# Another order for VectorE in the HGRN stage of a 27,412-instruction block: evacuations and weight sums of the seven products among gathers, exponents and decays

## The chip, the core and the metric

The program runs on one NeuronCore of a Trainium2 chip. The metric is the device time of one execution in microseconds; the lower the better. Engines are called by their names: TensorE (PE in the profile; PEld is its weight load), VectorE (DVE), ScalarE (ACT), GpSimd (POOL), and SyncE's queue, which issues the loads (SP). All data are f32.

## The reference, cut to what matters

Two models are run one after the other; the first has two layers, and each begins with one wide projection, three mixers that read it, and a gated sum of them. The change concerns the second mixer, HGRN2, and three slices of the projection (`q_lat`, `hg_i`, `hg_g`) that are computed in the same stretch.

```python
h = rmsnorm(x, norm_mix[l])
(u_ssm, q_lat, kv_lat, k_rope, hg_q, hg_f, hg_i, hg_g, gate_logits) = split(h @ w_in[l])

def hgrn2_mixer(q, f_logit, i_in, g, lb, g_norm, w_o):        # 4 heads, chunks of 64 of 256 tokens
    f = lb + (1 - lb) * sigmoid(f_logit);  log_f = log(f);  k = 1 - f
    def chunk_step(state, chunk):
        q_n, k_n, v_n, lf_n = chunk                            # q_n = silu(q)
        b = cumsum(lf_n)
        decay = where(causal, exp(b[t] - b[s]), 0)
        attn = einsum('bhtd,bhsd,bhtsd->bhts', q_n, k_n, decay)
        o_n = attn @ v_n + (q_n * exp(b)) @ state
        state = exp(b_last) * state + (k_n * exp(b_last - b)).T @ v_n
        return state, o_n
    o = rmsnorm(scan(chunk_step), g_norm) * silu(g)
    return o @ w_o
```

## The kernel before

**Levels.** The kernel has no state and no loop over chunks: the decayed attention of all 256 tokens is made in levels. For a block size m (128, 64, 32, 16, 8, 4, 2, 1, the list `HG_STEPS` on line 730) VectorE makes differences of the cumulated logarithms to the block's middle (`exponents`, lines 2099 and 2100), ScalarE turns them into exponentials (`decays`, line 1683), VectorE multiplies keys and queries by them (`decay`, lines 2110 and 2111), TensorE multiplies the two (`level_job`: lines 1288, 1292 and 1300), and VectorE collects the result from PSUM under a mask (`gather`: lines 2121, 2124/2125, 2129). There is one more level, "0", the diagonal, which needs no decay. Level number n uses buffers n % 2, so that exponents n+1 are made ahead of decay n; decay n also waits until level n-2 has been multiplied.

**Seven products.** Each of the three slices of the projection (`ql`, `hi`, `hg`, 512 columns each) is a product of a 2x2 block matrix of weights with one of tokens, made with seven block products instead of eight. TensorE makes them in four jobs, each with a PSUM bank of its own: `PRODUCTS = {"a": (1, 2), "b": (6, 5), "c": (7, 4), "d": (3,)}` (line 757). Products 5, 6, 7 and 3 need sums of weight quarters, numbers 0, 1, 2 and 3, which VectorE makes (`mix_early_weights`, line 2149), and products 5, 6, 7 and 4 need differences of tokens (`mix_early_tokens`, line 2139), made once for all three slices. The quarters lie in the weight ring where SyncE's queue loads them; sum 0 goes to SCR (to vx for `hi`), sum 1 to uT, sum 2 stays in the ring, and sum 3 overwrites sum 0, so it is made only when job b is done. VectorE brings the products together when it evacuates a job (`early_store`: job a L2162 or L2160, job b L2172, L2173 and sum 3, job c L2162/L2178/L2162, job d L2162; L2160 stands for L2162 in `hi`); ScalarE first copies half of job a (L1716). In the trace a product on TensorE is known by what it reads: for `ql` and `hg` (line 1260) jobs a are `hT,ring`, product 6 `G,uT`, 5 `G,SCR`, 7 `vm,ring`, 4 `craw,ring`, 3 `hT,SCR`; `hi` has line 1255.

**Order.** Each engine runs its own list, written out by hand, and they meet at semaphores. TensorE's list (line 733) is

```python
HG_VISITS = [(("kvl",), ("128", "0")), (("ql a", "ql b", "ql c", "ql d"), ("64", "32")),
             (("krope", "hi a", "hi b"), ("16", "8")), (("hi c", "hi d", "hg a", "hg b"), ("4", "2")),
             (("hg c", "hg d", "u0"), ("1",))]
```

in which the first of each pair are products and the second levels. Jobs take six PSUM banks in turn, so a job also waits until the job six places ahead of it has been evacuated. TensorE counts the weight sums in one semaphore in the order `ql` 0 to 3, `hi` 0 to 3, `hg` 0 to 3; level number n waits for decay n, that is, level "32" for decay 2, "16" for decay 3, "8" for decay 4, "4" for decay 5 and "2" for decay 6. VectorE's list is the loop over n from 0 to 7 at line 2187. The stage runs once in each layer: from 62 to 128 us in the first, from 657 to 727 us in the second.

Of the kernel before, what the change touches and what calls it, by code (L numbers as in the profile page):

```python
# [927 lines left out]
def first_block_layer(nc, block, layer, a, m, sems, books):  # L928
# [6 lines left out]
    sig, next_sig = sems["named"][layer], sems["named"][layer + 1]  # L935
# [62 lines left out]
    hg, uT, ql, kv, krope, kx, vx, vm = (m[n] for n in ("hg", "uT", "ql", "kv", "krope", "kx", "vx", "vm"))  # L998
# [36 lines left out]
    def early_quarters(eng, key):  # L1035


        split = "p k (m g n) -> p k g m n" if key == "hi" else "p k (g m n) -> p k g m n"
        w = [ring.arrived(eng, f"{key}.{h}").rearrange(split, g=2, m=2) for h in range(2)]
        return [[w[half][:, :, :, m_, :] for half in range(2)] for m_ in range(2)]  # L1040

    def early_sums(eng, key):


        first = vx[:, :, :].rearrange("p t n -> p (t n)") if key == "hi" else SCR[:, 3072:4096]
        first, second = (x.rearrange("p (k g n) -> p k g n", g=2, n=P) for x in (
            first, uT.rearrange("p k t -> p (k t)")))
        return [first, second, early_quarters(eng, key)[1][0], first]
# [47 lines left out]
    for c in range(MLA_H // 2):  # L1096
        def strip(h, width, c=c):
            at = width * ((2 * c + h) % (P // width))
            return slice(at, at + width)
# [4 lines left out]
                    lambda h, n, c=c, strip=strip: kN[strip(h, NOPE), c, 0:n]),  # L1104
                   (lambda h, t, c=c, strip=strip: qR[strip(h, ROPE), c // 2, t * P:(t + 1) * P],
                    lambda h, n, strip=strip: krope[strip(h, ROPE), 0:n])],
# [785 lines left out]
    def _(dve):  # L1892
# [221 lines left out]
        def gather(level):  # L2114

            name = f"level {level}"
            b = jobs.full(dve, name)
            if level == "128":  # L2120
                jobs.release(V.tensor_copy(A0[:, :, P:S], b.rearrange("p (h t) -> p h t", t=P)), name)
            elif level == "64":
                b = b[:, 0:HG_H * HALF].rearrange("p (h t) -> p h t", t=HALF)
                V.tensor_copy(A0[0:HALF, :, HALF:P], b[0:HALF])
                jobs.release(V.tensor_copy(A1[0:HALF, :, HALF:P], b[HALF:P]), name)
            else:
                li = LEVELS.index(int(level)) - 1 if level != "0" else len(LEVELS) - 1
                mask = m["levels"][:, li * HALF:(li + 1) * HALF].unsqueeze(1).broadcast_to([P, HG_H * TT, HALF])
                jobs.release(V.copy_predicated(near.rearrange("p h t n -> p (h t) n"), mask,
                                               b.rearrange("p (n c) -> p n c", c=HALF)), name)  # L2130
                jobs.evacuated(dve, name)
# [10 lines left out]
        def mix_early_weights(key, which):  # L2142


            q, made = early_quarters(dve, key), early_sums(dve, key)
            for i in which:
                x, y, op = ((q[1][0], q[1][1], ALU.add), (made[0], q[0][0], ALU.subtract),
                            (q[0][0], q[1][0], ALU.subtract), (q[0][1], made[1], ALU.subtract))[i]
                link(V.tensor_tensor(made[i], x, y, op))
                dve.sem_inc(sig["weights_mixed"], 1)  # L2150

        def early_store(name):


            key, job = name.split()
            u = EARLY.index(key)

            def put(m_, n, x, y):
                if key == "hi":
                    return V.tensor_tensor(hv[:, n, S * m_:S * m_ + S], x, y, ALU.add)  # L2160
                made = ql if key == "ql" else hg.rearrange("p (h t) -> p h t", t=S)
                return V.tensor_tensor(made.rearrange("p (g m) (n t) -> p g m n t", m=2, n=2)[:, :, m_, n, :],  # L2162
                                       x.rearrange("p (g t) -> p g t", g=2), y.rearrange("p (g t) -> p g t", g=2),
                                       ALU.add)

            b = jobs.full(dve, name)
            first, second = b[:, 0:S], b[:, S:2 * S]
            if job == "a":
                dve.wait_ge(sig["parts_copied"], u + 1)
                jobs.release(put(0, 0, early_one, second), name)  # L2170
            elif job == "b":
                link(V.tensor_tensor(early_two, early_one, first, ALU.add))  # L2172
                jobs.release(V.tensor_tensor(early_four, early_two, second, ALU.add), name)  # L2173
                mix_early_weights(key, (3,))
                jobs.evacuated(dve, name)
            elif job == "c":
                put(1, 1, early_four, first)
                link(V.tensor_tensor(early_one, early_two, first, ALU.add))  # L2178
                jobs.release(put(1, 0, early_one, second), name)
            else:  # L2180
                jobs.release(put(0, 1, early_four, first), name)
                for x in "acd":
                    jobs.evacuated(dve, f"{key} {x}")
                dve.sem_inc(sig["units_made"], 1)

        exponents(0)
        for n in range(len(HG_STEPS)):
            if n + 1 < len(HG_STEPS):
                exponents(n + 1)
            if n == 6:  # L2190
                if layer == 0:
                    dve.wait_ge(sig["rope_tables"], 1)
                early_store("hg a")
            decay(n)
            if n == 1:
                dve.wait_ge(sig["normed"], KT)
                mix_early_tokens((0, 1))
                jobs.full(dve, "cT im")
                mix_early_weights("ql", (0, 1))
                dve.wait_ge(sig["c_made"], 2)  # L2200
                mix_early_tokens((2, 3))
                mix_early_weights("ql", (2,))
            if n == 2:
                early_store("ql a")
                early_store("ql b")
                mix_early_weights("hi", (0,))
                early_store("ql c")
                early_store("ql d")
                mix_early_weights("hi", (1,))
            if n == 4:  # L2210
                early_store("hi b")
            if n == 6:
                early_store("hg b")
                dve.wait_ge(sig["latents_squared"], 1)
                V.tensor_tensor(ql_sq[:, 0:2, :], ql_sq[:, 0:2, :], ql_sq[:, 2:4, :], ALU.add)
                V.tensor_tensor(kv_sq[:, 0, :], kv_sq[:, 0, :], kv_sq[:, 1, :], ALU.add).then_inc(
                    sig["latents_squared"], 1)
            if n >= 1:
                gather(HG_STEPS[n - 1])
            if n == 1:  # L2220
                dve.wait_ge(sig["attn_cleared"], 2)
                gather("0")
            if n == 2:
                whole_turns(0)
            if n == 3:
                early_store("hi a")
                mix_early_weights("hi", (2,))
            if n == 5:
                early_store("hi c")
                early_store("hi d")  # L2230
                mix_early_weights("hg", (0, 1, 2))
            if n == 6:
                early_store("hg c")
            if n == 7:
                early_store("hg d")
                refine("square latents", 2, [(slice(0, S), rstd[:, 0:S], QR),
                                             (slice(S, 2 * S), rstd[:, S:2 * S], KVR)], ojobs)
                norm("qn", ql, ql, 4, sig["latents_normed"])
                norm("kvn", kv, kv, 2, sig["latents_normed"], rstd[:, S:2 * S])
# [142 lines left out]
        b = jobs.full(dve, "krope swap")  # L2382
# [29 lines left out]
        for c in range(4):  # L2412
# [5 lines left out]
            b = jobs.full(dve, f"glu out{c}")  # L2418
# [5 lines left out]
            for n, name in ((2, f"hgrn out{c}"), (1, f"mla out{c}")):  # L2424
                b = jobs.full(dve, name)
# [15 lines left out]
        for u in range(MIX_UNITS):  # L2441
# [7 lines left out]
            b = jobs.full(dve, f"M{u} a")  # L2449
            link(add_mix(0, 0, gate_one))  # L2450
            jobs.release(add_mix(0, 0, b[:, S:2 * S]), f"M{u} a")
            b = jobs.full(dve, f"M{u} b")
# [7 lines left out]
            b = jobs.full(dve, f"M{u} c")  # L2460
# [7 lines left out]
            b = jobs.full(dve, f"M{u} d")  # L2468
# [72 lines left out]
        for u in range(FF_STEPS):  # L2541
            dve.wait_ge(sig["parts_copied"], UNITS_AHEAD + u + 1)
            b = jobs.full(dve, f"a{u}")
            jobs.release(V.tensor_tensor(whole[:, :, 0, 0, :], by_two(one), by_two(b[:, S:2 * S]), ALU.add), f"a{u}")
            b = jobs.full(dve, f"b{u}")
# [7 lines left out]
            b = jobs.full(dve, f"c{u}")  # L2553
# [10 lines left out]
            b = jobs.full(dve, f"d{u}")  # L2564
# [17 lines left out]
        for u in range(FF_STEPS, FF_STEPS + DOWN_STEPS):  # L2582
# [8 lines left out]
            b = jobs.full(dve, f"a{u}")  # L2591
            link(add(x[0][0], one[:, 0:P]))
            jobs.release(add(x[0][0], b[:, S:S + P]), f"a{u}")
            b = jobs.full(dve, f"b{u}")
# [8 lines left out]
            b = jobs.full(dve, f"c{u}")  # L2603
# [5 lines left out]
            if u == FF_STEPS + 1:  # L2609
# [3 lines left out]
                else:  # L2613
                    b = jobs.full(dve, "next params")
# [7 lines left out]
            b = jobs.full(dve, f"d{u}")  # L2622
# [1111 lines left out]
```

## Time and profile before

| what | us |
|---|---|
| median of 3 runs (lowest, highest) | 1553.63 (1552.65, 1555.0) |
| the profiled execution, its own time | 1556.37 |
| its span in the trace | 1554.6 |
| TensorE busy | 1530.2 |
| VectorE busy | 985.9 |
| ScalarE busy | 444.1 |

The profiled execution's time is 1.8 us over its span, and 2.7 us over the median. Times in the trace count from the span's start. A row of a timeline gives start, duration, engine, line, operation, output and inputs by the program's names, the count of instructions that were merged and, in brackets, how long the engine had been idle and what released it; DVEq is VectorE's instruction queue, where a semaphore is raised after an instruction. Instructions of VectorE overlap at their ends, so a row's start plus its duration can lie up to 0.1 us after the next row's start.

### The profile page before, as it was taken

To read this page: it belongs to the slowest core of one execution; us is meant where nothing else is said; L and a number is where in the kernel's file an instruction comes from. 1 tells how busy PE (TensorE), PEld (TensorE's weight loads), DVE (VectorE), ACT (ScalarE), POOL (GpSimd) and SP (SyncE) were. 2 spreads that over 40 slices of the span, in tenths; PEclk is the share of its full clock that TensorE was granted. 3 is DMA by queue.
4 is the path that set the end of the run, shared out by engine and by line. 5 is a ranking of instruction groups with operands and counts; after the bars stand their busy time and mean duration, and the time that the engine had idled before them with its cause. 6 is when DMAs were issued, how large, how long until landed. Compare 5 with 4: busy or idle time off the path is not lost.

```text
span 1554.6 us, 27412 instructions
## 1 busy us (share of the span) xinstructions
PE 1530.2 (98%) x11071; PEld 1354.2 (87%) x11071; DVE 985.9 (63%) x1868; ACT 444.1 (29%) x940; POOL 12.4 (1%) x26
## 2 busy tenths in 40 slices
PE   8999999999999999999999999999999999999998
PEld 7988869898899999888878899799999787678887
DVE  5788886454667774488897353567775565435662
ACT  5334424013100001333423201300001356524441
POOL 1000000000000000100000000000000000000000
PEclk9999999999999999999999999999999999999999
DMA  8443453362565444433343442474454745463320
GB/s 281 176 163 109 149 151 110 118 206 84 169 237 163 160 172 161 139 133 123 135 137 109 158 139 84 163 271 163 157 165 168 246 157 217 168 228 121 136 108 28
DMA packets 172383, 243.37 MB, mean 157 GB/s; under 512 B 16830, under 2 KB 95332, under 8 KB 172260
## 3 DMA queue, kind: packets, MB, share of 16 engines
q1 hardware_dynamic: 170372, 237.96, 44.7%
q10 hardware_dynamic: 1888, 3.67, 0.7%
q8 instruction: 90, 1.47, 0.4%
q14 instruction: 33, 0.27, 0.1%
HBM read 240.56 MB, written 1.05 MB: 155 GB/s over the span
## 4 chain that ended last, share of the span: by engine, by line
PE 92%; DVE 5%; issue 1%; ACT 1%; DMA 0%; SPq 0%; DVEq 0%; POOL 0%; ACTq 0%
PE psum L628 35%; PE psum L1580 27%; PE psum L1460 7%; PE psum L2966 3%; PE psum L639 2%; PE psum L1260 2%; PE psum L444 2%; PE psum L3058 2%; PE psum L427 2%; PE psum L460 1%; PE psum L1389 1%; PE psum L3066 1%; PE psum L662 1%; PE psum L1361 1%; PE psum L1346 1%
## 5 line engine op out<-in xcount | busy, mean ns | idle before, releaser
L628 PE MATMUL psum<-hT,ring 128*128 128x256 f32 x1680 | 370.7, 380 | 0.6 <-DVE hT L1911 0.4
L628 PEld LDWEIGHTS psum<-hT,ring 128*128 128x128 f32 x1680 | 316.6, 190 | 48.4 <-issue 6.6
L628 PE MATMUL psum<-uT,ring 128*128 128x256 f32 x384 | 84.9, 380 | 0.0
L1580 PE MATMUL psum<-hT,ring 128*128 128x128 f32 x704 | 82.4, 275 | 1.0 <-issue 1.0
L628 PEld LDWEIGHTS psum<-uT,ring 128*128 128x128 f32 x384 | 72.6, 190 | 10.4 <-DVE uT L1123 0.6
L1580 PEld LDWEIGHTS psum<-hT,ring 128*128 128x128 f32 x704 | 80.4, 192 | 1.5 <-issue 1.5
L1864 ACT ACTIVATE SCR<-SCR 128x512 f32<-128x512 f32 x22 | 13.9, 630 | 219.2 <-DVEq L2567 219.2
L509 DVE TENSOR_TENSOR psum<-psum,const 128x512 f32<-128x512 f32 (+3 forms) x40 | 22.0, 569 | 65.8 <-PE psum L444 65.0
L490 ACT ACTIVATE SCR<-psum,stats 128x128 f32<-128x128 f32 (+2 forms) x128 | 49.9, 407 | 21.8 <-DVE stats L523 21.7
L1580 PE MATMUL psum<-G,ring 128*128 128x128 f32 x400 | 47.8, 276 | 0.0
L1859 ACT ACTIVATE SCR<-psum 128x256 f32<-128x256 f32 (+1 forms) x30 | 10.7, 356 | 128.6 <-PE psum L1580 128.6
L476 ACT ACTIVATE SCR<-psum 128x512 f32<-128x512 f32 (+2 forms) x60 | 26.3, 496 | 71.9 <-PE psum L460 71.9
L1580 PEld LDWEIGHTS psum<-G,ring 128*128 128x128 f32 x400 | 46.1, 192 | 0.1
L2966 PE MATMUL psum<-memT,ring 128*128 128x256 f32 x192 | 43.8, 388 | 0.0
L1580 PE MATMUL psum<-vx,kx 128*128 128x128 f32 x352 | 42.9, 275 | 0.0
L1580 PE MATMUL psum<-vx,hg 128*128 128x128 f32 x352 | 42.9, 275 | 0.0
L1580 PE MATMUL psum<-uT,ql 128*128 128x128 f32 x352 | 42.9, 275 | 0.0
L1580 PE MATMUL psum<-uT,ring 128*128 128x128 f32 x352 | 42.9, 275 | 0.0
L1580 PE MATMUL psum<-hT,vm 128*128 128x128 f32 x352 | 42.9, 275 | 0.0
L1610 ACT ACTIVATE G<-psum 128x512 f32<-128x512 f32 x24 | 14.3, 598 | 96.0 <-PE psum L628 96.0
L2966 PEld LDWEIGHTS psum<-memT,ring 128*128 128x128 f32 x192 | 37.0, 196 | 5.2 <-issue 0.2
L1580 PEld LDWEIGHTS psum<-vx,kx 128*128 128x128 f32 x352 | 41.1, 192 | 0.0
(607 smaller groups left out, 2961.8 us busy)
## 6 DMA issues: line engine op xcount, KB each, us to landing
ring<-in_w_in SPq DMA_DIRECT2D x46, 1024.0 KB, 7.0
ring<-in_ffn_w_gate_up SPq DMA_DIRECT2D x88, 512.0 KB, 5.7
ring<-in_w_ada SPq DMA_DIRECT2D x24, 1024.0 KB, 8.9
ring<-in_ffn_w_down SPq DMA_DIRECT2D x16, 1024.0 KB, 6.2
ring<-in_w_in_odd SPq DMA_DIRECT2D x16, 1024.0 KB, 7.5
ring<-in_w_in_even SPq DMA_DIRECT2D x10, 1024.0 KB, 7.0
ring<-in_x_w_kv SPq DMA_DIRECT2D x8, 1024.0 KB, 6.0
ring<-in_ssm_w_glu SPq DMA_DIRECT2D x8, 1024.0 KB, 6.0
```

Of the source, the lines that this page charges most:

```text
L427: ins = nc.tensor.matmul(self.obank[64 * h:64 * h + 64, s * P:S], v[h], self.column(j, s)[0:n, h, :], start=first and s == 0, stop=last an ...
L444: ins = nc.tensor.matmul(banks[i][h][:, t * S:t * S + n], q(h, t), k(h, n), start=at == t == 0, stop=at == last and t == TT - 1)
L476: ins = nc.scalar.activation(self.column(j, s)[0:n], b[0:n, 0:width].rearrange("p (h t) -> p h t", h=2), ACT.Copy)
L490: ins = nc.scalar.activation(self.row(i, h, t, n), b[:, t * S:t * S + n], ACT.Exp, bias=self.stat(i, 1)[:, h, t:t + 1], accum_out=self.sta ...
L509: ins = nc.vector.tensor_tensor(pick(view), pick(view), mask[:, heads], ALU.add)
L628: ins = nc.tensor.matmul(b[0:width, n * S:n * S + S], w[k // 4][:, k % 4, c0[n]:c0[n] + width], tile(k), start=k == 0, stop=k == kt - 1)
L639: ins = nc.tensor.matmul(b[:, n * S:n * S + width], src[:, k, t * P:(t + 1) * P], w[k // 4][:, k % 4, c0:c0 + width], start=k == 0, stop=k ...
L1260: ins = nc.tensor.matmul(b[:, at:at + P], weights[:, k, g, :], tokens, start=k == 0, stop=k == 3)
L1460: ins = nc.tensor.matmul(b[:, at:at + P], weights, tokens, start=k == 0, stop=k == 3)
L1580: ins = nc.tensor.matmul(banks[job][:, at:at + P], left, right, start=first, stop=last)
L2966: ins = nc.tensor.matmul(b[:, n * S:n * S + S], w[k // 4][:, k % 4, c0:c0 + P], z[:, k, :], start=n == 0 and k == 0, stop=n == 1 and k == ...
L3058: ins = nc.tensor.matmul(b[:, S * i:S * i + S], tokens, weights, start=k == 0, stop=k == 3)
```

## The change

Only VectorE's list changes, in both layers alike; the instructions are the same, and no other engine's list is touched.

```diff
         exponents(0)
         for n in range(len(HG_STEPS)):
+            if n == 2:
+                early_store("ql a")
+                early_store("ql b")
+                gather("128")
+                dve.wait_ge(sig["attn_cleared"], 2)
+                gather("0")
+            if n == 5:
+                mix_early_weights("hg", (0, 1))
             if n + 1 < len(HG_STEPS):
                 exponents(n + 1)
...
             if n == 2:
-                early_store("ql a")
-                early_store("ql b")
                 mix_early_weights("hi", (0,))
                 early_store("ql c")
                 early_store("ql d")
                 mix_early_weights("hi", (1,))
             if n == 4:
+                early_store("hi a")
+                mix_early_weights("hi", (2,))
                 early_store("hi b")
...
-            if n >= 1:
+            if n >= 2:
                 gather(HG_STEPS[n - 1])
-            if n == 1:
-                dve.wait_ge(sig["attn_cleared"], 2)
-                gather("0")
             if n == 2:
                 whole_turns(0)
-            if n == 3:
-                early_store("hi a")
-                mix_early_weights("hi", (2,))
             if n == 5:
                 early_store("hi c")
                 early_store("hi d")
-                mix_early_weights("hg", (0, 1, 2))
+                mix_early_weights("hg", (2,))
```

The first place on VectorE is after the sums of `ql`: the evacuations of jobs a and b and sum 3 go ahead of gathers "128" and "0", exponents 3 and decay 2. The piece of the difference begins with sum 2 of `ql` (`ring<-ring`) and ends in exponents 3.

```order
 L2149 TENSOR_TENSOR ring<-ring 128x8x128
+L2162 TENSOR_TENSOR ql<-SCR,psum 128x2x128
+L2172 TENSOR_TENSOR SCR<-SCR,psum 128x256
+L2173 TENSOR_TENSOR braw<-SCR,psum 128x256
+L2149 TENSOR_TENSOR SCR<-ring,uT 128x1024
 L2121 COPY SCR<-psum 128x4x128
 L2129 COPY_PREDICATED SCR<-levels,psum 128x512
```

The four added rows stood behind decay 2 (the L2110 and L2111 of 128x16x32) before, ahead of sum 0 of `hi`.

The second place is between level "32" and level "8": the evacuation of `hi` a (L2160) and sum 2 of `hi` (`ring<-ring 128x4x256`) go behind exponents 5 (L2099, L2100 of 128x128x4) and decay 4 (L2110, L2111 of 128x64x8).

```order
 L2129 COPY_PREDICATED SCR<-levels,psum 128x512
-L2160 TENSOR_TENSOR SCR<-SCR,psum 128x256
-L2149 TENSOR_TENSOR ring<-ring 128x4x256
 L2099 TENSOR_TENSOR G<-G 128x128x4
 L2100 TENSOR_TENSOR G<-G 128x128x4
 L2110 TENSOR_TENSOR QK<-G 128x64x8
 L2111 TENSOR_TENSOR QK<-G 128x64x8
+L2160 TENSOR_TENSOR SCR<-SCR,psum 128x256
+L2149 TENSOR_TENSOR ring<-ring 128x4x256
 L2172 TENSOR_TENSOR SCR<-SCR,psum 128x256
```

Decay 4 now has two instructions fewer ahead of it, and product 7 of `hi`, which reads sum 2, waits for decay 4 as well.

The third place is after gather "16" (L2129): sums 0 and 1 of `hg` go ahead of exponents 6 (128x256x2) and decay 5.

```order
 L2129 COPY_PREDICATED SCR<-levels,psum 128x512
+L2149 TENSOR_TENSOR SCR<-ring 128x1024
+L2149 TENSOR_TENSOR uT<-SCR,ring 128x1024
 L2099 TENSOR_TENSOR G<-G 128x256x2
 L2100 TENSOR_TENSOR G<-G 128x256x2
```

These two rows stood ahead of sum 2 of `hg` before, behind gather "8" and the evacuations of `hi` c and d.

## Rows read from the trace of the kernel before

**Rows 1.** Waits of TensorE, whole span: us in total, times, longest.

```profile
PE psum L1260 <- DVEq L2150: 4.4, 3, 2.4
PE psum L1300 <- DVEq L2112: 2.4, 2, 1.4
PE psum L1580 <- issue: 1.0, 2, 0.5
```

**Rows 2.** Timeline of TensorE, first layer.

```profile
76.86 1.95 PE L1260 MATMUL psum<-G,SCR 128*128 128x128 f32 x16
...
82.22 1.95 PE L1260 MATMUL psum<-hT,SCR 128*128 128x128 f32 x16
...
84.61 1.10 PE L1300 MATMUL psum<-QK 128*64 128x64 f32 x32
...
93.75 1.15 PE L1300 MATMUL psum<-QK 128*64 128x64 f32 x32
96.34 1.15 PE L1300 MATMUL psum<-QK 128*64 128x64 f32 x32 [1.44 <-DVEq L2112]
...
107.43 2.02 PE L1260 MATMUL psum<-G,uT 128*128 128x128 f32 x16 [0.99 <-DVEq L2150]
...
111.17 2.08 PE L1300 MATMUL psum<-QK 128*64 128x64 f32 x64
```

**Rows 3.** Timeline of TensorE, second layer.

```profile
672.11 1.95 PE L1260 MATMUL psum<-G,SCR 128*128 128x128 f32 x16
...
680.04 3.34 PE L1260 MATMUL psum<-hT,SCR 128*128 128x128 f32 x16 [2.41 <-DVEq L2150]
...
695.33 1.15 PE L1300 MATMUL psum<-QK 128*64 128x64 f32 x32 [0.95 <-DVEq L2112]
...
710.17 2.08 PE L1300 MATMUL psum<-QK 128*64 128x64 f32 x64
```

**Rows 4.** Timeline of VectorE, first layer.

```profile
67.22 1.23 DVE L2149 TENSOR_TENSOR ring<-ring 128x1024 f32<-128x1024 f32 x1 [0.33 <-DVE craw L2139]
...
78.84 0.42 DVE L2172 TENSOR_TENSOR SCR<-SCR,psum 128x256 f32<-128x256 f32 x1 [2.25 <-PE psum L1260]
...
81.19 1.22 DVE L2149 TENSOR_TENSOR vx<-ring 128x1024 f32<-128x1024 f32 x1 [0.34 <-DVE SCR L2149]
...
84.20 0.42 DVE L2162 TENSOR_TENSOR ql<-braw,psum 128x256 f32<-128x256 f32 x1 [0.43 <-PE psum L1260]
...
91.71 0.42 DVE L2160 TENSOR_TENSOR SCR<-SCR,psum 128x256 f32<-128x256 f32 x1
...
93.64 0.69 DVE L2099 TENSOR_TENSOR G<-G 128x512 f32<-128x512 f32 x1
...
95.45 0.69 DVE L2111 TENSOR_TENSOR QK<-G 128x512 f32<-128x512 f32 x1
...
110.89 0.68 DVE L2111 TENSOR_TENSOR QK<-G 128x512 f32<-128x512 f32 x1
```

**Rows 5.** Timeline of VectorE, second layer.

```profile
673.41 0.69 DVE L2121 COPY SCR<-psum 128x512 f32<-128x512 f32 x1
...
676.60 0.68 DVE L2111 TENSOR_TENSOR QK<-G 128x512 f32<-128x512 f32 x1
...
677.83 0.41 DVE L2172 TENSOR_TENSOR SCR<-SCR,psum 128x256 f32<-128x256 f32 x1
...
683.41 0.42 DVE L2162 TENSOR_TENSOR ql<-braw,psum 128x256 f32<-128x256 f32 x1 [0.67 <-PE psum L1260]
...
709.89 0.68 DVE L2111 TENSOR_TENSOR QK<-G 128x512 f32<-128x512 f32 x1
```

**Rows 6.** Timeline of ScalarE, first layer.

```profile
89.63 1.06 ACT L1683 ACTIVATE G<-G 128x1024 f32<-128x1024 f32 x1 [13.03 <-DVE G L2100]
```

**Rows 7.** Stretches: us, busy (instructions) by engine, granted clock, DMA share, GB/s.

```profile
680.60:683.60 3.00, 3.00 (x20) 2.78 (x20) 2.15 (x5) 0.00 (x0) 0.00 (x0) 0.50 0.00 0
675.00:680.00 5.00, 2.63 (x24) 2.44 (x22) 4.58 (x8) 1.06 (x1) 0.00 (x0) 1.00 0.00 0
```

## The prediction

> **What bounds the kernel now.** I read the waits of TensorE first, since it is busy for 1530.2 of 1554.6 us: whatever is to be won is idle time of TensorE, and whatever it is made to wait for is lost. Of this stage the list has two lines, the products (4.4 us in three waits) and the levels (2.4 us in two), and both wait for VectorE; the largest entry of products elsewhere is 1.0 us [rows 1]. The two timelines of TensorE then show where. In the first layer it waits 1.44 us before level "8" (at 96.34) and 0.99 us before product 6 of `hg` (107.43), 2.43 us in all [rows 2]. In the second it waits 2.41 us before product 3 of `ql` (680.04) and 0.95 us before level "8" [rows 3], and of the three waits for sums the third is what 4.4 leaves, 1.0 us [rows 1 to 3]; 4.36 us in all. Last I read VectorE's own idle time, which says whether it could have come sooner. In the first layer it waits 2.25 us for job b of `ql` (78.84) and then only 0.43 us, for job d (84.20), until decay 6 ends at 110.89 + 0.68 = 111.57 [rows 4]. In the second it runs through job b at 677.83 without a wait, waits 0.67 us at 683.41, and ends decay 6 at 709.89 + 0.68 = 710.57 [rows 5]. So from job b on VectorE is the bound of this stretch in both layers: it gives about 32 us of work with half a us of idle time, and TensorE's waits are where that work is late.
>
> **What the change removes.** In the second layer sum 3 comes earlier. Product 5 starts at 672.11 [rows 3]; in the first layer VectorE took job b 78.84 - 76.86 = 1.98 us after that product's start [rows 2, 4], so here it takes it at 674.09 instead of 677.83 [rows 5]. Sum 3 follows 2.0 us later (80.85 - 78.84 in the first layer, 80.85 being 81.19 less the 0.34 of idle time [rows 4]), at 676.1, and TensorE, ready at 680.04 - 2.41 = 677.63, doesn't wait. With that wait goes the low clock behind it: product 3 took 3.34 us where its like in the first layer took 1.95 [rows 2, 3], and the granted clock was 0.50 from 680.6 to 683.6 [rows 7], the lower of the two levels (1.2 GHz). That is 2.4 + 1.4 = 3.8 us at this place. In the first layer there is nothing to remove here: sum 3 ended at 80.85 and product 3 ran from 82.22 unheld [rows 2, 4].
>
> **What it adds.** Gathers "128" and "0", exponents 3 and decay 2 are now behind job b. Unheld they take 676.60 + 0.68 - 673.41 = 3.87 us [rows 5]. In the first layer VectorE ended its sums at 67.22 + 1.23 = 68.45 and did this block while it had to wait for job b anyway [rows 4]; now it idles from 68.45 to 78.84, but for one evacuation of 0.42 us, and begins the block after 80.85. Nothing covers it any more, and all that is queued behind it on VectorE (`hi` 0 and 1, gather "64", every later decay) is late by it. What is late next is TensorE's level "32", which needs decay 2: 80.85 + 0.20 + 3.87 = 84.9, and 0.20 until TensorE goes on (95.45 + 0.69 = 96.14 to the start at 96.34 [rows 2, 4]), 85.1 instead of 84.61. ScalarE's exponential of level "16" is late too, but takes 1.06 us and has stood idle for 13.03 us before the next one [rows 6], so it holds nobody.
>
> **The other two moves.** The evacuation of `hi` a and sum 2 of `hi` give 93.64 - 91.71 = 1.93 us back to decay 4 [rows 4], and then level "8" comes at 96.34 + 4.07 - 0.43 - 1.93 = 98.05 in the first layer: 4.07 is how much later `hi` 0 starts (80.85 + 0.20 + 3.87 + 0.33 = 85.25 against 81.19, with one hand-over between instructions as ahead of 67.22, 0.33 [rows 4], and one that I put at 0.20, between none and that), and 0.43 the wait for job d that falls away. Product 7 of `hi` then waits for sum 2: 97.85 + 0.2 + 1.8 (the 1.93 less a hand-over) + 0.2 = 100.05 against TensorE's 98.05 + 1.15 = 99.2, 0.85 us. Sums 0 and 1 of `hg` go ahead of decay 5 and are there long before product 6 needs them; that wait of 0.99 us goes, but the two sums only change places with other work that decay 6 needs as well. Their weights have landed by then: no load ran from 675 to 680 us [rows 7]. No move adds an instruction; SyncE's queue waits for TensorE as before, and loads that are issued some 3 us later are asked for much later still.
>
> **The sum** is made at decay 6, the last that TensorE meets VectorE at closely; after it TensorE runs on. First layer: VectorE needed 111.57 - 78.84 = 32.73 us from job b on; less 0.43, plus 3.87, plus hand-overs. There are two more than before, one around the block and one at `hi` a; each costs between nothing and the longest that the rows show, 0.34, so 0 to 0.7 us, and I take 0.3, nearer the middle. That is 36.5 us, decay 6 at 115.3 and level "2" at 115.5. Before, it was the second half of the pair at 111.17: 111.17 + 1.04 = 112.2 [rows 2]. **+3.3 us.** Second layer: 710.57 - 677.83 = 32.74, less 0.67, plus 3.87 and 0.3, makes 36.2; from 674.09 decay 6 ends at 710.3, level "2" at 710.5, where before it was at 710.17 + 1.04 = 711.2 [rows 3]. **-0.7 us.** Together +2.6: what the second layer wins at product 3 it pays back at levels "32" and "8", and the first pays without having won. Hand-overs between their bounds give +2.0 to +3.4. On the profiled execution this is 1556.37 + 2.6 = 1559.0; that execution is 2.7 us over the median of the runs, and I put the sum on the median: 1556.2.
>
> The Trainium skill (Perfetto Trace Analysis, Optimization Strategy) says to find the gaps of the contended engine, see which semaphore each waits for, and make that dependency start sooner. By that alone the five waits and the low clock would go, 2.43 + 4.36 + 1.4 = 8.2 us; the sum above differs because VectorE has no idle time from which to make them sooner.
>
> **Rivals.** *The clock falls again.* TensorE now waits some 2.3 us before level "8" (ready at 93.75 + 1.15 + 0.8 = 95.7, with 0.5 us for level "32" and an estimated 0.3 for level "16", whose decay is 3.6 us late) and 1.7 us before level "2" (ready at 98.05 + 0.85 + (107.43 - 0.99 - 96.34) + (112.2 - 107.43) = 113.8). A wait of 2.41 us was followed by the low clock, one of 1.44 by level matmuls of the same 1.15 us as elsewhere [rows 2, 3]. If it falls after the first, its 1.5 us (3 us at half speed) lie within the 1.7 us that TensorE would wait anyway: no price. If it falls after the second, they count: 1557.7 for one layer, 1559.2 for both. 1.7 is nearer to 1.44 than to 2.41: chance 0.15. The Trainium skill (TensorE: Matmul & The Clock Gate, What's actually happening) has the clock follow how busy TensorE has been, with these two levels, which the stretch at 680.6 bears out.
>
> *The waits go and do not come back*: the other side. It would take VectorE less than 36.4 us from job b to decay 6, by more than 1.3 us in each layer, for the sum to be a gain; with all five waits gone 1553.6 - 8.2 = 1545.4. Against it speak the 0.43 and 0.67 us that VectorE idled there. Chance 0.07.
>
> *The first layer's loss is taken up later*, where TensorE waits for something else: the change then does nothing that can be measured, 1552.6 to 1554.6. But TensorE's other waits for engines are small, and it would have to lose 3 us of them. Chance 0.13, for this and for whatever else cancels.
>
> **How the numbers follow.** The forecast has 0.65. Its own range is 1555.6 to 1557.7: the bounds of the hand-overs, and 0.7 us more where the executions before ran without the low clock at product 3 (VectorE then had no 0.67 us to wait at job d). This measurement can tell about 0.2%, 3.1 us, from no change. About a third of the forecast's chance (0.22) lies above that, with the 2.35 us between the lowest and the highest of the three runs, and nearly all of the clock's (0.14); with 0.02 of the third rival, which could cancel the other way, slower has 0.38. Faster has the second rival and 0.01 of the third, 0.08; the rest, 0.54, is no change. The range goes from 1551.6, the third rival less a us of scatter, to 1560.0, both clock falls and the same scatter; the second rival and the worst of the rest stay outside.
>
> **What would show it.** Right: no wait before product 3 in the second layer, at full clock; the wait before product 6 of `hg` gone in both; new waits before levels "32" (0.5 us), "8" (over 2 us), product 7 of `hi` and "2" (1.5 us or more); VectorE idle for most of 68 to 79 us in the first layer, and without a wait from job b to decay 6; the stage's end 3.3 us later in the first layer and, against that, 0.7 us earlier in the second. Wrong: a VectorE that reaches decay 6 before 112.0 us in the first layer, TensorE waits of under 1 us at level "2", or a low clock behind level "2".

## The result

The changed kernel takes 1557.61 us (median of 18 runs, 1556.32 to 1560.19) where the kernel before, run beside it, takes 1554.70: 2.9 us more, a ratio of 1.0018 with a 95% interval of 1.0011 to 1.0025. One of the 18 executions of the kernel before took 3933.04 us; without it their median is 1554.45, and the difference is 3.2 us. The forecast was 1556.2 us, 2.6 us more than before, in a range of 1551.6 to 1560.0; 1.1 of the 1.4 us that it lies too low come from the kernel before, for which it took the 1553.63 of three runs.

TensorE's list of waits has turned round: the levels now wait 5.8 us in five waits, and the waits for sums are nearly gone. The columns are the total in us, the number of waits and the longest.

```profile
PE psum L1300 <- DVEq L2112: 5.8, 5, 2.3
...
PE psum L1255 <- DVEq L2150: 0.5, 1, 0.5
...
PE psum L1260 <- DVEq L2150: 0.3, 1, 0.3
```

Before, it was 4.4 us for sums and 2.4 us for levels [rows 1]. The timeline of TensorE shows where the waits are now, in the first layer (up to 115.19) and in the second (673.70 to 713.24); the last two rows are landmarks for further down.

```profile
85.16 1.15 PE L1300 MATMUL psum<-QK 128*64 128x64 f32 x32 [0.35 <-DVEq L2112]
...
97.97 1.30 PE L1300 MATMUL psum<-QK 128*64 128x64 f32 x32 [2.27 <-DVEq L2112]
99.74 3.19 PE L1255 MATMUL psum<-ring,vm 128*128 128x256 f32 x8 [0.46 <-DVEq L2150]
...
113.45 1.15 PE L1300 MATMUL psum<-QK 128*64 128x64 f32 x32
115.19 1.15 PE L1300 MATMUL psum<-QK 128*64 128x64 f32 x32 [0.58 <-DVEq L2112]
...
673.70 2.02 PE L1260 MATMUL psum<-G,uT 128*128 128x128 f32 x16 [0.29 <-DVEq L2150]
...
680.92 1.95 PE L1260 MATMUL psum<-hT,SCR 128*128 128x128 f32 x16
...
683.83 1.15 PE L1300 MATMUL psum<-QK 128*64 128x64 f32 x32 [0.35 <-DVEq L2112]
...
696.64 1.98 PE L1300 MATMUL psum<-QK 128*64 128x64 f32 x32 [2.27 <-DVEq L2112]
698.55 3.78 PE L1255 MATMUL psum<-ring,vm 128*128 128x256 f32 x8
702.12 2.31 PE L1255 MATMUL psum<-ring,craw 128*128 128x256 f32 x8
...
713.24 2.09 PE L1300 MATMUL psum<-QK 128*64 128x64 f32 x64
...
731.17 7.17 PE L628 MATMUL psum<-hT,ring 128*128 128x256 f32 x32
...
1347.52 1.92 PE L662 MATMUL psum<-ring,c_wide 128*32 128x512 f32 x16
```

Product 3 of `ql` in the second layer (680.92) runs without a wait and at full speed, 1.95 us where it took 3.34 behind a wait of 2.41 [rows 3]. Level "32" waits in both layers (85.16 and 683.83, 0.35 us each), level "8" in both (97.97 and 696.64, 2.27 us each), level "2" in the first (115.19, 0.58 us). The timeline of VectorE, the first four rows from the first layer:

```profile
75.78 0.42 DVE L2162 TENSOR_TENSOR ql<-SCR,psum 128x256 f32<-128x256 f32 x1 [7.31 <-ACT SCR L1716]
78.87 0.42 DVE L2172 TENSOR_TENSOR SCR<-SCR,psum 128x256 f32<-128x256 f32 x1 [2.67 <-PE psum L1260]
...
81.10 0.69 DVE L2121 COPY SCR<-psum 128x512 f32<-128x512 f32 x1 [0.21 <-DVE SCR L2149]
...
114.30 0.69 DVE L2111 TENSOR_TENSOR QK<-G 128x512 f32<-128x512 f32 x1
...
669.01 0.69 DVE L2139 TENSOR_TENSOR G<-hT 128x512 f32<-128x512 f32 x1 [0.50 <-DVE QK L2111]
...
677.54 0.42 DVE L2172 TENSOR_TENSOR SCR<-SCR,psum 128x256 f32<-128x256 f32 x1 [0.19 <-PE psum L1260]
...
712.95 0.69 DVE L2111 TENSOR_TENSOR QK<-G 128x512 f32<-128x512 f32 x1
```

It idles 7.31 us and then 2.67 us for jobs a and b of `ql`, where it had waited 2.25 us for job b after doing the block of gathers, exponents and decay [rows 4]. The block begins at 81.10, and decay 6 ends at 114.30 + 0.69 = 114.99 instead of 111.57. In the second layer the evacuation of job b moves up, from 13.4 us after the stage's first level matmul (677.83 - 664.40) to 10.0 us (677.54 - 667.50). Last the stretches that tell the clock; the last number but two of a row is the granted clock.

```profile
98.80:102.00 3.20, 2.74 (x16) 2.12 (x13) 2.81 (x5) 3.19 (x4) 0.00 (x0) 0.50 0.25 87
115.20:118.00 2.80, 2.80 (x47) 2.73 (x48) 2.55 (x5) 0.64 (x1) 0.00 (x0) 1.00 0.00 0
...
696.20:702.80 6.60, 6.16 (x42) 5.26 (x43) 5.81 (x9) 5.73 (x6) 0.00 (x0) 0.50 0.32 122
1352.70:1359.30 6.60, 5.58 (x35) 4.59 (x34) 2.70 (x12) 2.47 (x12) 0.00 (x0) 1.00 1.05 406
```

Behind the wait before level "8" it is 0.50, the low clock, in both layers, in the second for 6.6 us; behind level "2" (115.2) it is 1.00.

**Why the two profiled executions differ by only 0.5 us.** Their spans are 1554.6 and 1555.1. The 3.07 us that the stages lost are there at 731.17 against 728.10 in the kernel before, and still there, 3.07, at 1347.52 against 1344.45 in the second model. These are the two rows of TensorE's timeline before:

```profile
728.10 7.17 PE L628 MATMUL psum<-hT,ring 128*128 128x256 f32 x32
...
1344.45 1.92 PE L662 MATMUL psum<-ring,c_wide 128*32 128x512 f32 x16
```

Then the execution of before had a stretch at the low clock, 6.6 us in a part that the change doesn't touch,

```profile
1349.60:1356.20 6.60, 5.82 (x23) 4.27 (x22) 2.74 (x13) 2.52 (x12) 0.00 (x0) 0.50 1.05 406
```

where the changed kernel's execution had 1.00 (1352.7 above). The ten profiles of the experiments have such a stretch of some 3 or 7 us at this place too. So the medians of many runs measure the change, and a single pair of executions doesn't.

### The profile page after: what moved, and what is told of

The parts are those of the page before. It is cut to its first block, busy times and chain, and to the rows that moved or that the text cites. A ratio compares the mean times of both kernels' runs of the same rounds, so it can differ in the third digit from the quotient of the medians.

```text
span 1555.1 us, 27418 instructions
## 1 busy us (share of the span) xinstructions
PE 1530.8 (98%) x11071; PEld 1354.9 (87%) x11071; DVE 985.5 (63%) x1868; ACT 444.1 (29%) x940; POOL 13.3 (1%) x26
## 4 chain that ended last, share of the span: by engine, by line
PE 94%; DVE 4%; issue 1%; ACT 1%; DMA 1%; DVEq 0%; SPq 0%; ACTq 0%
PE psum L628 35%; PE psum L1580 27%; PE psum L1460 7%; PE psum L2968 3%; PE psum L639 2%; PE psum L1260 2%; PE psum L444 2%; PE psum L3060 2%; PE psum L427 1%; PE psum L1255 1%; PE psum L1389 1%; PE psum L460 1%; PE psum L3068 1%; PE psum L662 1%; PE psum L1361 1%
## 5 line engine op out<-in xcount | busy, mean ns | idle before, releaser
L1580 PEld LDWEIGHTS psum<-vx,hg 128*128 128x128 f32 x352 | 41.1, 192 | 0.0
```

Source lines behind the costliest of these rows:

```text
L1580: ins = nc.tensor.matmul(banks[job][:, at:at + P], left, right, start=first, stop=last)
```

## The experiments

Three theories are set against each other. A: VectorE is the bound from job b of `ql` to decay 6, and what is put behind job b is late by its length. B: the low clock behind TensorE's longer waits makes the loss. C: the two other moves make it. Beside the time I give for each layer the stage's length, from the first matmul of level "128" to the first of product 7 of `hg`, the difference of two rows of TensorE's timeline; one execution each.

| kernel | median us | before beside it | ratio, 95% interval | first layer | second layer |
|---|---|---|---|---|---|
| before | | | | 43.85 | 47.78 |
| changed | 1557.61 | 1554.70 | 1.0018 (1.0011 to 1.0025) | 46.91 | 47.75 |
| first move alone | 1561.33 | 1554.49 | 1.0049 (1.0037 to 1.0062) | 48.11 | 49.15 |
| other two moves alone | 1553.90 | 1554.49 | 0.9999 (0.9990 to 1.0008) | 43.39 | 46.77 |
| first move in the second layer only | 1555.35 | 1554.49 | 1.0002 (0.9993 to 1.0011) | 43.40 | 47.08 |
| all moves, first layer only | 1558.22 | 1554.49 | 1.0030 (1.0019 to 1.0042) | 46.93 | 47.66 |
| changed, TensorE kept busy | 1558.97 | 1554.95 | 1.0023 (1.0015 to 1.0032) | 46.93 | 47.46 |
| changed, whole turns in the wait | 1558.52 | 1554.95 | 1.0020 (1.0011 to 1.0029) | 45.79 | 47.46 |
| late sum, early turns | 1552.13 | 1554.95 | 0.9982 (0.9974 to 0.9991) | 41.18 | 46.06 |
| the same without the first move | 1551.40 | 1554.95 | 0.9974 (0.9963 to 0.9985) | 41.18 | 45.69 |
| the same, token differences early | 1550.05 | 1554.97 | 0.9971 (0.9959 to 0.9982) | 41.17 | 44.01 |
| first move alone, TensorE kept busy | 1559.47 | 1554.97 | 1.0030 (1.0018 to 1.0042) | 47.39 | 49.67 |

**The first move alone.** Against the changed kernel:

```diff
-            if n == 5:
-                mix_early_weights("hg", (0, 1))
...
             if n == 4:
-                early_store("hi a")
-                mix_early_weights("hi", (2,))
...
+            if n == 3:
+                early_store("hi a")
+                mix_early_weights("hi", (2,))
...
-                mix_early_weights("hg", (2,))
+                mix_early_weights("hg", (0, 1, 2))
```

> Only the first of the three moves, in both layers: jobs a and b of ql and sum 3 ahead of gathers 128 and 0, exponents 3 and decay 2; sum 2 of hi and sums 0 and 1 of hg stand as before. Theory A (VectorE is the bound from job b to decay 6, and the block of 3.9 us that is put behind job b makes the loss): the first layer loses 3.5 us, the second is within 0.5 us of before, so 3 to 4 us slower than before. Theory B (the low clock behind TensorE's longer waits makes the loss): the wait before level 8 grows to some 4 us, so the loss is larger than the changed kernel's, 5 us or more. Theory C (the two other moves make the loss, sum 2 of hi behind decay 4 above all): within 1 us of before.

It lost 6.8 us, more than A said and in B's range; C is out. The timeline of TensorE has level "8" and product 7 of `hi`, first and second layer:

```profile
100.21 1.60 PE L1300 MATMUL psum<-QK 128*64 128x64 f32 x32 [4.19 <-DVEq L2112]
101.75 3.15 PE L1255 MATMUL psum<-ring,vm 128*128 128x256 f32 x8
...
699.84 1.97 PE L1300 MATMUL psum<-QK 128*64 128x64 f32 x32 [3.97 <-DVEq L2112]
701.75 3.52 PE L1255 MATMUL psum<-ring,vm 128*128 128x256 f32 x8
```

The wait of 4 us is as A has it (2.27 + 1.93), but behind it level "8" takes 1.60 and 1.97 us instead of 1.15 and product 7 3.15 and 3.52 instead of 1.99, and the one wait that comes later in the first layer, 1.00 us before product 6 of `hg` in the next run, is too short to take it all up. So the clock has a share where the wait is that long. How large, the next run asks, with TensorE kept at work during that wait:

```diff
-            for h in range(HG_H):
+            for _, h in itertools.product(range(4 if level == "16" else 1), range(HG_H)):
                 if level == "128":
```

> Only the first of the three moves, as in the first experiment, but TensorE multiplies level 16 four times into the same bank (3.2 us more in each layer), so that it works through most of its wait of 4 us before level 8. If the clock is what the first experiment lost beyond 3.4 us, the low clock behind level 8 is gone and the kernel is 3 to 4 us slower than before instead of 6.8. If VectorE's order alone made that loss, it stays at 6 to 7 us.

4.5 us instead of 6.8, between the two times that were expected, and the intervals of the two ratios still overlap. In the first layer the clock held, the wait is 1.38 us, product 7 follows at full speed, and the layer lost 47.39 - 43.85 = 3.5 us, what A said of the order alone; the clock's share there is 48.11 - 47.39 = 0.7 us:

```profile
100.14 1.15 PE L1300 MATMUL psum<-QK 128*64 128x64 f32 x32 [1.38 <-DVEq L2112]
101.22 1.99 PE L1255 MATMUL psum<-ring,vm 128*128 128x256 f32 x8
...
111.24 2.02 PE L1260 MATMUL psum<-G,uT 128*128 128x128 f32 x16 [1.00 <-DVEq L2150]
```

In the second layer TensorE was not kept at work: 117 of the 128 matmuls of level "16" ran, and then it stood for 2.41 us, in which it waited for nothing that the profile shows ("issue"). The last 11 stand in the second row together with the 32 of level "8":

```profile
693.95 3.62 PE L1300 MATMUL psum<-QK 128*64 128x64 f32 x117
699.98 2.03 PE L1300 MATMUL psum<-QK 128*64 128x64 f32 x43 [2.41 <-issue]
```

Behind this the clock fell, and the layer is longer than with the first move alone (49.67 against 49.15). Why TensorE stood there is open, and this run shows the clock's share in the first layer only.

**The other two moves alone.** Against the changed kernel:

```diff
-            if n == 2:
-                early_store("ql a")
-                early_store("ql b")
-                gather("128")
-                dve.wait_ge(sig["attn_cleared"], 2)
-                gather("0")
...
             if n == 2:
+                early_store("ql a")
+                early_store("ql b")
                 mix_early_weights("hi", (0,))
...
-            if n >= 2:
+            if n >= 1:
                 gather(HG_STEPS[n - 1])
+            if n == 1:
+                dve.wait_ge(sig["attn_cleared"], 2)
+                gather("0")
```

> Only the second and third move, in both layers; jobs a and b of ql, sum 3 and the block stand as before. Theory A: the waits before level 8 and product 6 of hg go, but decay 6 ends where it did, so level 2 waits some 2 us instead: 0.3 us per layer, 0.5 us faster in all. Theory B: the same waits, so within 1 us as well. Theory C: 2 to 3 us slower.

0.6 us faster, not to be told from none; C is refuted. The first layer's stage is 0.46 us shorter; of the second's 1.01 us a part is not the moves', since product 3 of `ql`, behind a wait of 2.40 us as before, ran in 2.02 us here and not in 3.34. TensorE's timeline in the first layer shows the trade that A names: the wait before level "8" is gone, product 7 of `hi` waits 0.35 us and level "2" 1.80 us.

```profile
96.29 1.97 PE L1255 MATMUL psum<-ring,vm 128*128 128x256 f32 x8 [0.35 <-DVEq L2150]
...
108.78 1.15 PE L1300 MATMUL psum<-QK 128*64 128x64 f32 x32
111.74 1.15 PE L1300 MATMUL psum<-QK 128*64 128x64 f32 x32 [1.80 <-DVEq L2112]
```

**The layers apart.** The first move in the second layer only, the others in both; and all three in the first layer, none in the second. The first of the two, against the changed kernel:

```diff
-            if n == 2:
+            if n == 2 and layer == 1:
                 early_store("ql a")
                 early_store("ql b")
                 gather("128")
...
+            if n == 2 and layer == 0:
+                early_store("ql a")
+                early_store("ql b")
...
-            if n >= 2:
+            if n >= 2 or n == 1 and layer == 0:
                 gather(HG_STEPS[n - 1])
+            if n == 1 and layer == 0:
+                dve.wait_ge(sig["attn_cleared"], 2)
+                gather("0")
```

> The changed kernel, but with the first move in the second layer only. Theory A: the first layer gains 0.3 us, the second stays as in the changed kernel (about even), so 0.3 us faster than before, within 1 us. Theory B: the low clock behind level 8's wait is left in the second layer, so 1 to 2 us slower than before. Theory C: 2 to 3 us slower.

The other of the two, in the same way:

```diff
-            if n == 2:
+            if n == 2 and layer == 0:
                 early_store("ql a")
                 early_store("ql b")
...
-            if n == 5:
+            if n == 5 and layer == 0:
                 mix_early_weights("hg", (0, 1))
...
+            if n == 2 and layer == 1:
+                early_store("ql a")
+                early_store("ql b")
...
-                early_store("hi a")
-                mix_early_weights("hi", (2,))
+                if layer == 0:
+                    early_store("hi a")
+                    mix_early_weights("hi", (2,))
...
-            if n >= 2:
+            if n >= 2 or n == 1 and layer == 1:
                 gather(HG_STEPS[n - 1])
+            if n == 1 and layer == 1:
+                dve.wait_ge(sig["attn_cleared"], 2)
+                gather("0")
...
+            if n == 3 and layer == 1:
+                early_store("hi a")
+                mix_early_weights("hi", (2,))
...
-                mix_early_weights("hg", (2,))
+                mix_early_weights("hg", (2,) if layer == 0 else (0, 1, 2))
```

> All three moves in the first layer, none in the second. Theory A: the whole loss is the first layer's, 3.0 us slower than before. Theories B and C: both layers share it, so 1.5 us slower.

With the change in the first layer alone the kernel is 3.7 us slower, and that layer as long as in the changed kernel: the loss is the first layer's, against B and C. With the first move in the second layer alone the time is that of before within its interval, which speaks against C but does not part A from B; the second layer's stage is 0.70 us shorter than before, the 0.7 of the prediction, with the low clock for one stretch of some 3 us and no wait before product 6 of `ql`.

**TensorE kept busy.** The changed kernel with level "16" multiplied three times:

```diff
-            for h in range(HG_H):
+            for _, h in itertools.product(range(3 if level == "16" else 1), range(HG_H)):
```

> The changed kernel, but TensorE multiplies level 16 three times into the same bank (two times 32 matmuls more, 2.2 us, in each layer), so that it works while it would wait for decay 4, before level 8. Theory A: full clock behind level 8; the first layer unchanged, the second 0.45 us faster since level 2 waits for decay 6 alone: 0 to 0.7 us faster than the changed kernel. Theory B: the loss goes, 2.5 us or more faster than the changed kernel. Theory C: no difference.

No gain: 4.0 us slower than before where the changed kernel is 2.9, with intervals that overlap. The clock held in both layers,

```profile
98.00:102.00 4.00, 3.03 (x41) 2.75 (x42) 3.60 (x6) 3.97 (x5) 0.00 (x0) 1.00 0.52 193
696.00:702.80 6.80, 5.78 (x74) 5.09 (x70) 6.16 (x9) 6.35 (x6) 0.00 (x0) 1.00 0.40 152
```

but in the first layer the time that TensorE saved behind level "8" it waits before level "2", 1.82 us instead of 0.58, and that level starts where it did, counted from the stage's first level matmul (115.58 - 69.73 = 45.85 us, in the changed kernel 115.19 - 69.36 = 45.83):

```profile
98.35 1.15 PE L1300 MATMUL psum<-QK 128*64 128x64 f32 x32 [0.40 <-DVEq L2112]
...
112.61 1.15 PE L1300 MATMUL psum<-QK 128*64 128x64 f32 x32
115.58 1.15 PE L1300 MATMUL psum<-QK 128*64 128x64 f32 x32 [1.82 <-DVEq L2112]
```

So B is out for the changed kernel. The second layer is 0.29 us shorter than in the changed kernel where A said 0.45.

**Less work on VectorE's way.** The changed kernel with one instruction of VectorE, the whole turns, moved into its wait for job b in the first layer:

```diff
                 early_store("ql a")
+                if layer == 0:
+                    whole_turns(0)
                 early_store("ql b")
...
-            if n == 2:
+            if n == 2 and layer == 1:
                 whole_turns(0)
```

> The changed kernel with one edit: in the first layer the whole turns (one instruction, 1.1 us) go between the evacuations of jobs a and b of ql, where VectorE idles for 2.7 us. Theory A: every later row of VectorE up to decay 6 comes 1.1 us earlier, and level 2 with it, 0.6 us if TensorE is held up by the clock, 1.1 us if not: 0.6 to 1.1 us faster than the changed kernel. Theories B and C: no difference, as the waits before level 8 and product 7 of hi keep their length.

```profile
76.11 1.22 DVE L2028 SCALAR_TENSOR_TENSOR QK<-QK 128x1024 f32<-128x1024 f32 x1
78.86 0.42 DVE L2172 TENSOR_TENSOR SCR<-SCR,psum 128x256 f32<-128x256 f32 x1 [1.53 <-PE psum L1260]
```

In VectorE's timeline the instruction (L2028) lies in the wait, which falls from 2.67 to 1.53 us, and the first layer's stage is 1.12 us shorter, as A said. The time doesn't show it: 3.6 us over before against 2.9, with intervals 2.2 us wide or more. Inconclusive as to the time.

**Orders that are faster.** The first move in the second layer only, with two edits that take work off the way to decay 6: the whole turns as above, and sum 2 of `hg` behind decay 6.

```diff
             if n == 6:
+                mix_early_weights("hg", (2,))
                 early_store("hg b")
...
             if n == 5:
                 early_store("hi c")
                 early_store("hi d")
-                mix_early_weights("hg", (2,))
```

> The first move in the second layer only, the other two in both; sum 2 of hg behind decay 6 instead of ahead of exponents 7 in both layers (1.37 us off VectorE's way to decay 6), and in the first layer the whole turns (1.1 us) put between the evacuations of jobs a and b of ql, where VectorE waits for job b. Theory A: first layer without a wait of TensorE, 2.4 us gained; second layer decay 6 1.4 us earlier, 1.8 us gained if the clock holds behind level 8, none if it falls for two stretches as in the changed kernel: 2.4 to 4.2 us faster than before. Theory B: the second layer keeps its wait before level 8 and its low clock, and the first had none: within 1 us of before. Theory C: slower than before.

2.8 us faster than before. The same without the first move in either layer:

> As the kernel with the late sum and the early turns, but without the first move in either layer. Theory A: first layer 2.4 us gained; second layer keeps the wait of 2.4 us before product 3 of ql and its low clock, loses the waits before level 8 and product 6, and decay 6 comes 1.4 us earlier: 1.7 us gained; 4.1 us faster than before. If the first move is worth its place in the second layer, the kernel with it is faster than this one by the wait, 2 us or more; by theory A it is not, within 1 us.

3.6 us faster: in the second layer too the first move is worth nothing beside these edits. The wait before product 3 is back, 2.41 us, and this time at full clock (product 3 in 2.02 us, level "64" in 0.69), first in the timeline of TensorE, then in the stretch:

```profile
677.35 2.02 PE L1260 MATMUL psum<-hT,SCR 128*128 128x128 f32 x16 [2.41 <-DVEq L2150]
679.30 0.69 PE L1292 MATMUL psum<-QK 128*64 128x64 f32 x16
```

```profile
677.40:680.50 3.10, 3.10 (x56) 2.98 (x58) 2.73 (x5) 0.00 (x0) 0.00 (x0) 1.00 0.00 0
```

The last one moves the first two token differences of the second layer ahead of decay 0, where VectorE waited 2.0 us for ScalarE:

```diff
+            if n == (0 if layer else 1):
+                dve.wait_ge(sig["normed"], KT)
+            if n == 0 and layer == 1:
+                mix_early_tokens((0, 1))
             decay(n)
             if n == 1:
-                dve.wait_ge(sig["normed"], KT)
-                mix_early_tokens((0, 1))
+                if layer == 0:
+                    mix_early_tokens((0, 1))
```

> The kernel with the late sum and the early turns and without the first move, with one more edit: in the second layer the first two token differences (1.5 us) go ahead of decay 0, where VectorE waits 2.0 us for ScalarE. Theory A: all of VectorE's later rows of the second layer come 1.6 us earlier, sum 3 of ql among them, so that product 3 waits under 1 us instead of 2.4 and level 2 comes 1.6 us earlier: 1.5 to 2 us faster than the kernel without the edit, 5 to 6.5 us faster than before. Theory B (the clock decides): as the kernel without the edit, within 0.5 us.

1550.05 us, 4.9 us faster than before and faster than both kernels; its stage is 1.68 us shorter in the second layer than without the edit, and in time it is a little short of what was expected. In VectorE's timeline the two differences (L2139) fill the wait before decay 0 down to 0.56 us,

```profile
656.70 0.68 DVE L2139 TENSOR_TENSOR G<-hT 128x512 f32<-128x512 f32 x1
657.53 0.69 DVE L2139 TENSOR_TENSOR G<-hT,G 128x512 f32<-128x512 f32 x1
658.78 0.69 DVE L2110 TENSOR_TENSOR QK<-G 128x512 f32<-128x512 f32 x1 [0.56 <-ACT G L1683]
```

and in TensorE's product 3 waits 0.91 us and level "2" 0.27 us:

```profile
675.66 2.02 PE L1260 MATMUL psum<-hT,SCR 128*128 128x128 f32 x16 [0.91 <-DVEq L2150]
...
702.76 1.15 PE L1300 MATMUL psum<-QK 128*64 128x64 f32 x32
704.17 1.15 PE L1300 MATMUL psum<-QK 128*64 128x64 f32 x32 [0.27 <-DVEq L2112]
```

## Why the prediction was right

**The first layer.** Predicted: +3.3 us, decay 6 at 115.3, level "2" at 115.5. Measured: the stage 46.91 - 43.85 = 3.06 us longer, decay 6 at 114.99, level "2" at 115.19. The term that was a little too large is the hand-overs: I gave 0.3 us for two more, and VectorE took 114.99 - 78.87 = 36.1 us from job b to decay 6, not 36.5, so in sum they cost nothing. That it is the block behind job b is shown by the first move with TensorE kept busy (3.5 us in this layer at full clock, without what the second move gives back) against the other two moves alone (0.46 us shorter), and by the whole turns: 1.1 us of work taken off the way behind job b made the stage 1.12 us shorter.

**The second layer.** Predicted: -0.7 us; measured: -0.03. Two things are in the difference. First, the clock. I had the low clock behind level "8" as possible and free: "its 1.5 us (3 us at half speed) lie within the 1.7 us that TensorE would wait anyway". It fell in both layers. In the first it cost nothing, as argued: level "2" waits 0.58 us instead of 1.7 and starts when VectorE lets it. In the second it stayed for 6.6 us, product 7 of `hi` took 3.78 us and product 4 2.31, and level "2" started at 713.24 + 1.04 = 714.3, behind decay 6 (712.95 + 0.69 = 713.6, and 0.2). What was mis-sized is the length: I had priced 3 us of the low clock. One such stretch is free here too: the kernel with the whole turns in the wait has the changed kernel's order in this layer and a clock of 0.56 from 697.0 to 700.0, and its stage takes 47.46 us, as with TensorE kept busy and the clock at 1.00. The 6.6 us cost 47.75 - 47.46 = 0.3 us. Second, in the changed kernel product 6 of `ql` waited 0.29 us at 673.70 for sum 1, since VectorE idled 0.50 us ahead of the first token difference (669.01) where it had gone straight on. The stage from level "128" to level "64" is 15.30 or 15.31 us in the five kernels that have the first move in both layers and 14.94 or 14.95 in the two that have it in the second only: 0.36 us more, and with the clock's 0.3 this is the difference. It goes with the first move in the first layer, not with the second layer's own order, since the kernel with all moves in the first layer only, whose second layer has the order of before, has it as well:

```profile
673.73 2.02 PE L1260 MATMUL psum<-G,uT 128*128 128x128 f32 x16 [0.30 <-DVEq L2150]
```

What this is, stays open.

**The waits.** Before level "8" 2.3 us predicted, 2.27 measured; level "32" 0.5 us later, measured 0.55; product 7 of `hi` 0.85, measured 0.46 in the first layer, as sum 2 let it start 0.3 us earlier than I had it (99.74 against 100.05) and level "8" ahead of it took 1.30 us instead of 1.15; product 6 of `hg` without a wait, as predicted. One of the signs of being wrong did appear: level "2" waits under 1 us, 0.58 in the first layer and not at all in the second. It was badly chosen, because the low clock before it uses up that wait, which the prediction itself had as possible: with the clock at 1.00 (TensorE kept busy) the wait is 1.82 us, and the level starts at the same time.

**The rivals.** The clock behind level "2" did not fall in the profiled execution. The waits did come back, as waits of levels, so the gain of 8.2 us was not to be had by this order; it takes other edits, which move work into VectorE's idle time, to win some of it. And nothing took the loss up later: it is 3.07 us at 731 and at 1347 us alike.

**The sum.** Predicted +2.6, the two stages +3.0, the medians +2.9. That it comes so close is in part luck: the first layer was put 0.24 us too high and the second 0.67 too low. Between stage lengths and medians there are up to 2 us in the experiments (first move in the second layer only: -1.2 us in the stages, +0.9 in time). A part is that the profiled execution of before had the low clock at product 3, which the wait of 2.41 us doesn't always bring. Another is in the mean granted clock of whole executions: beside the experiments the kernel before takes 1552.5 to 1554.1 us where it was 0.999 and 1554.8 to 1557.8 where it was 0.996, and its profiled execution has 0.996. Two executions of the changed kernel with TensorE kept busy had 0.999 too; they take 1556.6 us, 3.5 more than the median of the five such executions of before beside them (1553.1). The stages say 3.4, with an estimate for the second layer of before: 46.93 - 43.85 = 3.08, and 47.46 against 47.78 less the 0.67 us that VectorE waited behind the slow product 3 [rows 5]. So without the low clock in either kernel the order costs about 3.5 us, against the 2.6 + 0.7 = 3.3 that the prediction has for that case. The rest of the gap I have not settled.

## What to carry to other kernels

An order that helps one pass over a piece of code can hurt another pass over the same code: ask of each pass what the engine was waiting for when the moved block ran. Work that fills a wait costs nothing until it is moved behind that wait, and then it costs its length, less what idle time lies behind it (here 3.5 us for 3.87 us of work). Where an engine was the bound for thirty microseconds, rearranging its rows mostly moved the waits of the others; what won was to move rows into its idle time or behind the last row that anyone waits for.

## What the runs showed that was not expected

A wait of TensorE of 2.40 or 2.41 us before product 3 was followed by the low clock in two profiled executions (before, and all moves in the first layer only) and not in two others (the other two moves alone, and the kernel without the first move, 677.35). Waits of 2.27 us were followed by some 3 us of it in one layer and some 7 in the other, and in the kernel with the whole turns in the wait even a wait of 1.34 us before level "8" was, 0.53 from 98.7 to 101.9 with product 7 of `hi` in 3.48 us. Where the repeated matmuls kept TensorE at work, in three layers of four, the clock held; this gave no time where another engine was the bound.
